# Expert outputs scaled early and added into the residual rows by accumulating scatters

## What was changed

The routing weights are computed earlier in `route` and stored as two further columns of the rows of `h_d` (row width `HW` = 1026 instead of 1024), so that the gather of a block brings them along; GpSimd picks each slot's weight (by the slot's parity) with two small operations for each block, and VectorE multiplies the hidden activations by it in the operation that it did before. The scatter adds its rows into `x3_d` in place of writing them to `y_d`. The experts are taken in another order (member by member of the groups, not group by group), so that a token's two experts are not in neighbouring blocks. The last stage loads `x3_d` alone, in 16 tiles that all have their own buffer, normalizes and stores; the early load of `x3_d` within `experts` is gone.

```diff
+HW = D + 2
...
 # cross_attention
-                sp.dma_start(h_d[i * P:(i + 1) * P, :], xn[:, i % 2, :]).then_inc(h_out[i % 2], 16)
+                sp.dma_start(h_d[i * P:(i + 1) * P, 0:D], xn[:, i % 2, :]).then_inc(h_out[i % 2], 16)
...
 # route, GpSimd: ahead of the first two gathers
             pool.wait_ge(rows_set, 1)
+            pool.wait_ge(wts_out, 16)
...
 # route, ScalarE
+            act.wait_ge(wts_set, 1)
+            act.dma_start(h_d[:, D:HW].rearrange("(i p) a -> p i a", p=P), wts[:]).then_inc(wts_out, 16)
...
 # route, VectorE: moved here, ahead of the table, from the end of the stage
             dve.sem_inc(ready, 1)
+            dve.wait_ge(ex, 2)
+            link(V.tensor_reduce(gm[:, :, 3:4], pg[:], AX, ALU.add))
+            link(V.tensor_scalar(gm[:, :, 4:5], gm[:, :, 2:3], 1.0, None, ALU.add))
+            link(V.tensor_tensor(gm[:, :, 3:4], gm[:, :, 3:4], gm[:, :, 4:5], ALU.mult))
+            link(V.reciprocal(wts[:, :, 0:1], gm[:, :, 3:4]))
+            link(V.tensor_tensor(wts[:, :, 1:2], wts[:, :, 0:1], gm[:, :, 2:3], ALU.mult))
+            dve.sem_inc(wts_set, 1)
...
 # experts, SyncE
-            for j in range(NT // 2):
...
-                sp.dma_start(raw[:, r, i, :].rearrange("p (t d) -> p t d", d=D),
-                             x3_d[2 * j * P:2 * (j + 1) * P, :].rearrange("(t p) d -> p t d", p=P)).then_inc(x3_in[j], 16)
...
 # experts, GpSimd
+            def weight(b, s, free=True):
+                if free:
+                    pool.wait_ge(hid, b)
+                nc.gpsimd.tensor_tensor(pair[:, s, :], xg[:, s, D:HW], pq[:, bass.ds(b, 1), :].rearrange("p a n -> p (a n)"), ALU.mult).then_inc(paired, 1)
+                pool.wait_ge(paired, b + 1)
+                nc.gpsimd.tensor_tensor(wy[:, s:s + 1], pair[:, s, 0:1], pair[:, s, 1:2], ALU.add).then_inc(wy_set, 1)
...
-                nc.gpsimd.indirect_dma_start(y_d, bass.IndirectOffsetOnAxis(ap=iy[:, s:s + 1].bitcast(U32), axis=0), y[:, s, :], None,
-                                             bounds_check=2 * T - 1, oob_is_err=False).then_inc(st[s], 16)
+                nc.gpsimd.indirect_dma_start(x3_d, bass.IndirectOffsetOnAxis(ap=iy[:, s:s + 1].bitcast(U32), axis=0), y[:, s, :], None,
+                                             bounds_check=T - 1, oob_is_err=False, compute_op=ALU.add).then_inc(st[s], 16)
...
                 for s in range(2):
+                    b = 2 * t + s
+                    pool.wait_ge(turned, b - 1)
+                    weight(2 * t + (s - 2), s)
                     gather(2 * t + s, s)
                     scatter(2 * t + (s - 4), s)
...
 # experts, VectorE
-                V.tensor_tensor(hm[:, s, :], psG[s][:, FF:], sg[:, s, :], ALU.mult).then_inc(hid, 1)
+                dve.wait_ge(wy_set, b + 1)
+                V.scalar_tensor_tensor(hm[:, s, :], psG[s][:, FF:], wy[:, s:s + 1], sg[:, s, :], ALU.mult, ALU.mult).then_inc(hid, 1)
...
-def combine(nc, raw, x3_in, y_d, wts, g, out):
...
+def finish(nc, x3_d, g, out):
+        xs = s_.sb("xs", [P, NT, D])
...
+            for i in range(NT):
+                sp.dma_start(xs[:, i, :], x3_d[i * P:(i + 1) * P, :]).then_inc(x_in[i], 16)
+                if i == 0:
+                    sp.dma_start(gb[:], g.broadcast_to([P, D])).then_inc(g_in, 16)
+            for i in range(NT):
                 sp.wait_ge(done, i + 1)
+                sp.dma_start(out[i * P:(i + 1) * P, :], xs[:, i, :]).then_inc(stored, 16)
...
 # kernel: the order of the experts' weights
-                                 ...], 1),
+                                 ...], 1)[np.arange(E).reshape(G, EG).T.ravel()],
```

More of the change, by code:

```diff
@@ L1927, in select @@
         for a in range(2):
-            link(V.scalar_tensor_tensor(sel["expert"][:, a, tiles].unsqueeze(2), sel["ci"][:, 0], 8.0, sel["ci"][:, 1 + a], ALU.mult, ALU.add))
-            link(V.tensor_tensor(sel["asg"][:, a, tiles, :].rearrange("p t (g e) -> p t g e", g=G), ohg[:].unsqueeze(3).broadcast_to(S4),
+            link(V.scalar_tensor_tensor(sel["expert"][:, a, tiles].unsqueeze(2), sel["ci"][:, 1 + a], 8.0, sel["ci"][:, 0], ALU.mult, ALU.add))
+            link(V.tensor_tensor(sel["asg"][:, a, tiles, :].rearrange("p t (e g) -> p t g e", g=G), ohg[:].unsqueeze(3).broadcast_to(S4),
                                  oh[:, a].unsqueeze(2).broadcast_to(S4), ALU.mult))
@@ L1934, in select, with route @@
                 link(V.tensor_tensor(sel["cp"][:, i, :], sel["cp"][:, i, :], sel["cp"][:, i - 1, :], ALU.add))
-def route(nc, cst, lt, lg, sel, wts, tab, rows, meta, h_d, xg, x_in, load_first_experts):
+def route(nc, cst, lt, lg, sel, wts, tab, rows, meta, x3_d, h_d, xg, pq, x_in, load_first_experts):
     with ExitStack() as ctx:
@@ L1965, in route @@
             "step", "ex", "mm_k", "ready", "cols_set", "table", "last", "last_mm", "rows_set", "consts_set", "idle_set", "warm", "ixd"))
-        group_ready, pair_ready, lt_in = s_.sem("group_ready"), s_.sem("pair_ready"), s_.sem("lt_in")
+        group_ready, pair_ready, lt_in, wts_set, wts_out = (s_.sem(n) for n in ("group_ready", "pair_ready", "lt_in", "wts_set", "wts_out"))
+        odd = s_.sb("odd", [P, NB], I32)
         gm, pg, asg, cp = (sel[n] for n in ("gm", "pg", "asg", "cp"))
@@ L1984, in _ @@
             for s in range(2):
-                G_.indirect_dma_start(xg[:, s, :], None, h_d, bass.IndirectOffsetOnAxis(ap=ix[:, 2:3].bitcast(U32), axis=0),
+                G_.indirect_dma_start(xg[:, s, 0:D], None, x3_d, bass.IndirectOffsetOnAxis(ap=ix[:, 2:3].bitcast(U32), axis=0),
                                       bounds_check=T - 1, oob_is_err=False).then_inc(warm, 16)
@@ L2110, in _, with experts @@
             dve.sem_inc(rows_set, 1)
+            link(V.tensor_scalar(odd[:], tab[:], 1, None, ALU.bitwise_and))
+            link(V.tensor_copy(pq[:, :, 1], odd[:]))
+            link(V.tensor_scalar(pq[:, :, 0], pq[:, :, 1], -1.0, 1.0, ALU.mult, ALU.add))
             dve.wait_ge(last_mm, 1)
             link(V.tensor_copy(meta[:, 0:32], psK[0:1, 0:32]))
[L2114 to L2122, removed]
+def experts(nc, cst, h_d, x3_d, w_exp, pq, rows, meta, raw, r_in, xg, x_in, y):
     with ExitStack() as ctx:
@@ L2129, in experts @@
         idle_set = s_.sem("idle_set")
+        pair = s_.sb("pair", [P, 2, 2])
+        wy = s_.sb("wy", [P, 2])
+        paired, wy_set = s_.sem("paired"), s_.sem("wy_set")
         xh = s_.sb("xh", [P, 2, KD, P], F32R)
@@ L2206, in _ @@
         def _(pool):
+            def weight(b, s, free=True):
[4 more added lines that the diff above has]
+                nc.gpsimd.tensor_tensor(wy[:, s:s + 1], pair[:, s, 0:1], pair[:, s, 1:2], ALU.add).then_inc(wy_set, 1)
             def gather(b, s):
-                pool.wait_ge(turned, b - 1)
                 nc.gpsimd.tensor_copy(ix[:, s:s + 1], rows[:, bass.ds(b, 1)]).then_inc(ixd, 1)
+                pool.wait_ge(wy_set, b - 1)
                 pool.wait_ge(ixd, b - 1)
@@ L2215, in gather, with scatter @@
                                              bounds_check=T - 1, oob_is_err=False).then_inc(x_in[s], 16)
-            def scatter(b, s):
+            def scatter(b, s, again=False):
                 pool.wait_ge(ya, b + 2)
                 pool.wait_ge(yv, b + 2)
-                nc.gpsimd.tensor_copy(iy[:, s:s + 1], tab[:, bass.ds(b, 1)]).then_inc(iyd, 1)
+                if again:
+                    nc.gpsimd.tensor_tensor(idle[:], idle[:], idle[:], ALU.add)
+                nc.gpsimd.tensor_copy(iy[:, s:s + 1], ix[:, s:s + 1] if again else rows[:, bass.ds(b, 1)]).then_inc(iyd, 1)
                 pool.wait_ge(iyd, b + 1)
                 nc.gpsimd.tensor_tensor(idle[:], idle[:], idle[:], ALU.add)
-                nc.gpsimd.indirect_dma_start(y_d, bass.IndirectOffsetOnAxis(ap=iy[:, s:s + 1].bitcast(U32), axis=0), y[:, s, :], None,
-                                             bounds_check=2 * T - 1, oob_is_err=False).then_inc(st[s], 16)
+                nc.gpsimd.indirect_dma_start(x3_d, bass.IndirectOffsetOnAxis(ap=iy[:, s:s + 1].bitcast(U32), axis=0), y[:, s, :], None,
+                                             bounds_check=T - 1, oob_is_err=False, compute_op=ALU.add).then_inc(st[s], 16)
             nc.gpsimd.memset(idle[:], 0.0).then_inc(idle_set, 1)
@@ L2229, in _ @@
             for b in range(2, 4):
+                pool.wait_ge(turned, b - 1)
+                weight(b - 2, b % 2, False)
                 gather(b, b % 2)
@@ L2235, in _ @@
             for b in range(E - 4, E):
+                if b < E - 2:
+                    pool.wait_ge(turned, b + 3)
+                    weight(b + 2, b % 2)
                 scatter(b, b % 2)
             def more(b):
-                pool.wait_ge(turned, b)
                 gather(b, 0)
-                scatter(b, 0)
+                pool.wait_ge(turned, b + 1)
+                weight(b, 0)
+                scatter(b, 0, True)
             overflow(pool, more)
@@ L2436, in _ @@
             overflow(dve, more)
```

(48 more changed lines are left out.)

## The computation

```python
x = x + memory_cross_attention(...)                    # "x3" in the kernel
h = rmsnorm(x, g_moe)
group_prob = softmax(h @ w_rg + b_rg); g_idx = top_k(group_logits, 1)
top_vals, top_local = top_k(in_group_logits, 2)
combine = p_group * softmax(top_vals)                  # one weight for each of a token's two experts
def expert_block(xb, e):
    gate, up = split(xb @ w_gate_up[e], 2)
    return (silu(gate) * up) @ w_down[e]
y = zeros(N, D).at[tok_sorted].add(y_disp[dest] * w_sorted[:, None])
return rmsnorm(x + y, g_final)
```

## The kernel as it stood

| what | value |
|---|---|
| time, median of 3 runs (lowest to highest) | 2971.84 us (2968.24 to 2978.92) |
| profiled execution: its own time, its span | 2977.0 us, 2975.2 us |
| busy share of the span: PE, PEld, DVE, ACT, POOL | 91%, 70%, 54%, 43%, 20% |
| bytes moved by DMA, mean rate | 508.63 MB, 171 GB/s |
| HBM read, written | 432.20 MB, 108.33 MB |

### One profiled run, no edit

One profiled execution on the slowest core, in us unless ns is written; L12 is line 12 of the kernel. 1 busy time (PEld: TensorE's weight loads), 2 busy tenths in 40 slices (PEclk: granted clock), 3 DMA queues, 4 the chain that ended last, 5 costly groups with the idle time before them and its releaser, 6 DMA issues. The chain is left out here.

```text
span 2975.2 us, 37325 instructions
## 1 busy us (share of the span) xinstructions
PE 2706.8 (91%) x12702; PEld 2069.8 (70%) x12702; DVE 1617.3 (54%) x2211; ACT 1275.7 (43%) x2112; POOL 606.5 (20%) x708
## 2 busy tenths in 40 slices
PE   6999999999998999999799996899849999999980
PEld 5777787787765666667699995777736777766650
DVE  3624524424336665665544443565567676776658
ACT  4334334333325667766311113542315655655543
POOL 0000000000014555554222220000002222244420
PEclk9999999999998999999899998999969999999995
DMA  4253353453540311112453434122357999999988
GB/s 163 82 190 123 117 163 123 138 179 131 164 112 20 65 37 38 38 38 80 144 152 116 120 120 174 57 93 78 113 227 264 356 365 359 361 365 365 349 313 346
DMA packets 168848, 508.63 MB, mean 171 GB/s; under 512 B 40448, under 2 KB 69760, under 8 KB 140576
## 3 DMA queue, kind: packets, MB, share of 16 engines
q1 hardware_dynamic: 150016, 472.56, 45.9%
q0 software_dynamic: 18720, 34.64, 3.2%
HBM read 432.20 MB, written 108.33 MB: 182 GB/s over the span
## 5 line engine op out<-in xcount | busy, mean ns | idle before, releaser
L486 DVE TENSOR_TENSOR fr_wl<-fr_raw,fr_wh 128x1024 fp32r<-128x1024 f32 x128 | 156.8, 1225 | 467.0 <-ACT fr_wh L357 466.7
L2391 DVE TENSOR_TENSOR ex_gl<-ba_raw,ex_gh 128x2048 fp32r<-128x2048 f32 x128 | 290.2, 2290 | 148.9 <-ACT ex_gh L2322 148.8
L357 ACT CAST fr_wh<-fr_raw 128x1024 fp32r<-128x1024 f32 x128 | 134.0, 1047 | 489.8 <-PE fr_acc L281 485.7
L2322 ACT CAST ex_gh<-ba_raw 128x2048 fp32r<-128x2048 f32 x128 | 240.7, 1907 | 82.5 <-DMA ba_raw<-in_w_exp 43.1
L908 ACT ACTIVATE at_pf<-at_psS 128x512 f32<-128x512 f32 (+1 forms) x320 | 178.3, 558 | 168.7 <-PE at_psS L793 86.2
L1026 POOL TENSOR_TENSOR at_pl<-at_pf,at_ph 128x512 fp32r<-128x512 f32 (+1 forms) x160 | 195.5, 1222 | 263.0 <-ACT at_ph L909 262.4
L2286 PE MATMUL ex_psY<-ba_raw,ex_hT 128*128 128x512 f32 x512 | 231.7, 595 | 7.2 <-issue 6.3
L2265 PE MATMUL ex_psG<-ex_gh,ex_xh 128*128 128x512 f32 x512 | 225.5, 441 | 6.7 <-DVE ex_xl L2396 5.3
L982 DVE TENSOR_TENSOR at_pl<-at_pf,at_ph 128x512 fp32r<-128x512 f32 (+2 forms) x160 | 145.2, 911 | 140.1 <-ACT at_ph L909 136.9
L943 DVE TENSOR_REDUCE at_nm<-at_psA 128x1 f32<-128x512 f32 (+2 forms) x320 | 183.1, 605 | 66.6 <-PE at_psA L827 43.9
L2267 PE MATMUL ex_psG<-ex_gh,ex_xl 128*128 128x512 f32 x512 | 201.3, 393 | 0.0
(11 more groups left out here) (333 smaller groups left out, 6078.0 us busy)
## 6 DMA issues: line engine op xcount, KB each, us to landing
ba_raw<-in_w_exp SPq DMA_DIRECT2D x192, 1024.0 KB, 17.9
fr_raw<-in_w_slabs SPq DMA_DIRECT2D x128, 512.0 KB, 4.2
gates_d<-fr_gst SPq DMA_DIRECT2D x64, 256.0 KB, 4.6
mx_gt<-gates_d SPq DMA_DIRECT2D x64, 256.0 KB, 5.3
cb_ys<-y_d SPq DMA_DIRECT2D x16, 1024.0 KB, 11.2
xa_xe<-x_d SPq DMA_DIRECT2D x18, 512.0 KB, 5.5
mx_xr<-in_x SPq DMA_DIRECT2D x8, 1024.0 KB, 7.1
x_d<-mx_xo SPq DMA_DIRECT2D x8, 1024.0 KB, 5.0
```

The costliest lines, as they stand in the source:

```text
L2322: nc.scalar.copy(gh[:, s, i], raw[:, r, i, :].rearrange("p (k n) -> p k n", k=KD // 2)).then_inc(w_hi, 1)
L2391: V.tensor_tensor(gl[:, s, i], raw[:, r, i, :].rearrange("p (k n) -> p k n", k=KD // 2), gh[:, s, i], ALU.subtract).then_inc(w_lo, 1)
```

## Forecast, written ahead of the run

It took TensorE and the DMA engines as nearly coinciding limits in the expert stage, DMA on VectorE's side in the last; scatter +42, work ahead +4, last stage -27 gave +19, so 2991 us, range 2945 to 3035.

## Measured

Run time went up by 2.1%.

The changed kernel takes 3040.12 us (median of 4 runs, 3034.16 to 3044.89); the ratio to the kernel before is 1.0211, 95% interval 1.0196 to 1.0226 (the two medians alone, 3040.12 and 2971.84, would give 1.0230). So the change makes the kernel slower; whether by more than 2% the interval leaves open. The profiled execution took 3044.89 us, with a span of 3043.1 us against 2975.2.

The account below looks back on a forecast made before the run.

Parts of the forecast that it names:

- the price of the scatter: Expert stage: adding into memory costs one further pass, 16.8 MB at 365 GB/s, 46 us, about 42 reaching the end.
- never run dry: Expert stage: some five weight slabs always under way in the DMA queues, so added transfers lengthen it almost one for one.
- The 4 us taken off: Expert stage's tail: the early x3 load, 8.4 MB, leaves it, so about 42 of the scatter's 46 us reach the end.
- The rival in the prediction: Scatter: fetch overlaps write inside the DMA engines, adding no time; TensorE holds the stage, 2949 us; chance of faster 0.27.
- The last stage: After the experts: less data to load, 73.6 us falls to about 47, a gain of 27 us.
- The work ahead of the experts: Weights' chain on VectorE ahead of the table, and wider gather rows: 4 us added.
- GpSimd's two further operations: Expert stage: they fit GpSimd's idle time; no time was added for them.

## Afterwards

### Why the prediction was wrong in size, though not in direction

The prediction was 2991 us with a range to 3035; measured were 3040.1.

**The main cause.** An accumulating packet holds its DMA engine about twice as long (327 ns against 159 for 4096 bytes), and all of that fell on the half of the DMA engines that were already full. The partition in which a row lies decides which engine moves it: in the last block's scatter, 80 rows packed in the low partitions, 12 packets ran at a time and then 8. A block's filled slots, 64 on average, lay in the low partitions, so eight engines carried, for each block, 24 packets of weights, 8 gathered rows and 8 scattered rows. That is 24 x 309 + 16 x 155 ns (from one such row's start to the next's) = 9.9 us. The kernel before took 10.0 us a block, about what TensorE takes without a gap, so there the two limits coincided. With 308 ns for an added row the sum becomes 11.1 us; the trace shows 11.3. The other engines had little but weights, 7.4 us. This split is worked out; in the records, only 7 to 9 packets ran at a time for 16% of the time from 2400 to 2600 us, against 7% in the kernel before.

With a plain scatter in the changed kernel, the expert stage took 664.8 us in place of 735.7. With the scatter still accumulating and nothing but the slots' places changed, so that each engine had 4 of 64 rows to gather and 4 to scatter, it took 654.9, and the whole kernel 2955.3 us, 0.9926 of the kernel before; there was no time left with only 7 to 9 packets. Both sides are shown: take away the addition, or take away the crowding, and the loss is gone.

The Trainium skill's page "DMA: Bandwidth & Descriptors", section "The descriptor swizzle", states for a transfer of 1 MiB to 128 partitions which engine writes which partitions: an engine has four neighbouring partitions and the four 32 above, engines 0 to 7 the lower 64. The trace agrees for the scatter: 80 packed rows would then lie on 8 + 4 engines, and 12 packets ran at a time, then 8.

**The step that failed** is the price of the scatter: "one further pass: 16.8 MB at 365 GB/s, 46 us, of which about 42 reach the end". As time of the DMA engines it was about right: the packets' extra time, 4096 x 168 ns over 16 engines, is 43 us. (That this time goes into fetching the old rows is not shown: the profile puts the HBM reads at 415.49 MB with the addition and without it.) Turning it into time of the stage by a mean rate was wrong, twice over. With the rows on half of the engines the stage grew by 71 us, not 42. With the rows on all of them it took 654.9 us, no longer than the 655.4 of a kernel with a plain scatter and TensorE as gapless. A share of 93 to 95% was read as queues that "never run dry", so that added work would count "almost one for one"; by the sums above it was a mean of eight full engines and eight with time to spare. The sign that spoke against a common limit stood in the profile after: TensorE starved while the mean share fell to 90%. The 4 us taken off because an early load of x3 leaves the stage did not show: with a plain scatter, and without that load, the stage took 664.8 us against 664.7.

The Trainium skill's page "Collectives: The Full Stack", section "The bandwidth ceiling: the fold count and why AG ≠ RS ≠ AR", says of the reduce step of a ReduceScatter that it reads two sources through the same ring, where AllGather's copy reads one, which halves the rate. Packets 2.06 times as long agree with that, though no run here shows the second read.

**The rival in the prediction**, that the fetch overlaps the write and adds nothing to the DMA engines' time, did not happen: the packets took 327 ns instead of 159.

**The last stage** was to gain 27 us, from 25.2 MB at 73.6 us to 16.8 MB at 424 GB/s plus its ends. It gained 28.4 and takes 45.2 us. The loads of all 16 tiles are issued within the first 10 us, and the mean DMA share is 1.03 at 413 GB/s from 3003 to 3023 us.

**The work ahead of the experts**, the weights' operations and wider rows to gather, was put at 4 us; cross-attention and `route` together grew by 20.5. The order of the experts alone, put into the kernel before, made these two stages 11 us longer (252.3 and 48.7 us, against 244.4 and 45.4), where the prediction had not looked at the order at all. The eight writes of the one-hot table, now with a step of 16 bytes, grew by 7 us together (1.31 us each instead of 0.42); where the other 4 us go is open. The weights' five operations ahead of the table take 1.2 us. About 7 us more are GpSimd's wait for the weights' 8-byte columns, whose store landed 37 us after its issue, behind the first twelve weight slabs. That reading rests on the trace; no run moved the store.

**GpSimd's two further operations** were said to fit its idle time, and did: with the plain scatter, and these operations in place, the stage was as long as before.

The sum with the measured terms: +6.1 in unchanged code, +8.4, +0.2, +12.1, +71.0, -1.5, -28.4 = +67.9 us between the two spans, where +19 were forecast. The scatter's term was short by 29 us, the work ahead of the experts by 16.5, and 6 are the spread in unchanged code.

### What to carry to other kernels

Before pricing added transfer work by a mean DMA share, ask which DMA engines it falls on: where only part of the partitions has data, as with half-filled blocks, packets can pile up on some engines, and here those set the pace. Look at how many packets of such a transfer run at a time; if it is 8 of 16, another placing of the slots can be worth more than the change under study (here 85 us: 3040.1 to 2955.3, with another table and no further operation). And count the records after an experiment that was to balance something: a first table, meant to spread the slots, left 64 rows on 8 engines, and the stage still took 718.6 us.

### What the runs showed of the hardware that was not expected

- A packet of 4096 bytes that adds into memory held a DMA engine 327 ns, a plain one 159; GpSimd's issue of such a scatter took 1.61 us instead of 1.02.
- With the rows on all 16 DMA engines the mean DMA share stood at 0.99 to 1.02 from 2300 to 2860 us, beside 361 to 373 GB/s, and TensorE had no gap: a full mean share did not hold the stage up, while one of 0.90, unevenly spread, did.
- 2048 stores of 8 bytes issued in one transfer, 9 ns each by their records, landed 37 us after the issue beside 12.6 MB of weights.
- On VectorE, writing 128x256 bf16 values with a step of 16 bytes took 1.31 us, in order 0.42.
